# A hybrid encoder layer: own tokens and C projections loaded first, split products of 256 columns in one place of PSUM, convolution read from PSUM

### What is the reference?

```python
def causal_depthwise_conv(u, w, bias):
    k_taps = w.shape[0]
    seq = u.shape[1]
    up = jnp.pad(u, ((0, 0), (k_taps - 1, 0), (0, 0)))
    out = bias + w[0] * up[:, 0:seq]
    for k in range(1, k_taps):
        out = out + w[k] * up[:, k:k + seq]
    return out
...
    proj = x @ w_in
    z, xbc, dt, q, k, v, ga, gb = jnp.split(proj, IN_SPLITS, axis=-1)

    xbc = jax.nn.silu(causal_depthwise_conv(xbc, conv_w, conv_b))
    xs, bm, cm = jnp.split(xbc, (SSD_D_INNER, SSD_D_INNER + SSD_GROUPS * SSD_STATE), axis=-1)
    dt = jax.nn.softplus(dt.astype(F32) + dt_bias.astype(F32))
```

### What was edited?

The x of the core's own tokens comes as an array of its own and is the first transfer; the first load of weights is one chunk, then come the pack and, after two more loads, the x window. One wide chunk stands first, then the eight C chunks alternate with wide chunks, each C followed by its convolution; x is split after the fourth. The tall products write one place of 256 columns with three matmuls of 256. The first tap and the bias of the convolution are applied by ScalarE as it reads PSUM, and VectorE adds the other taps from PSUM; the bank is free when the convolution is done. `conv_index` numbers the convolutions in their new order. The number of wide chunks up to the end of the tall groups stays 112.

```diff
-FIRST_LIGHTS = 6
-LIGHTS = [13, 13, 13, 13, 12, 12, 11, 11]
+LIGHTS = [12, 12, 12, 12, 12, 12, 12, 11]
...
-    lights(FIRST_LIGHTS)
-    add("x_split")
+    lights(1)
+    for g in range(SSD_GROUPS):
+        lights(1)
+        add("tall", g, 1, chunk=True)
+        add("convolve", g, 1)
+        if g == SSD_GROUPS // 2 - 1:
+            add("x_split")
...
-            add("tall", g, f, chunk=True)
-
             following = {0: (g, 2), 1: None, FEATS - 1: (g + 1, 0)}.get(f, (g, f + 1))
+            if f != 1:
+                add("tall", g, f, chunk=True)
             if f and following and following[0] < SSD_GROUPS:
                 add("tall_split", *following)
-            add("convolve", g, f)
+            if f != 1:
+                add("convolve", g, f)
...
-    lone = set(range(total - len(LAST_COLS) - 1, total))
+    lone = {0} | set(range(total - len(LAST_COLS) - 1, total))
...
-            sp_eng.dma_start(pack[:], a["pack"]).then_inc(consts_landed, 16)
-            sp_eng.dma_start(x_raw[:].rearrange("p n k t -> p (n k t)"), a["x_win"]).then_inc(x_landed, 16)
+            sp_eng.dma_start(x_own[:].rearrange("p k t -> p (k t)"), a["x_own"]).then_inc(x_own_ready, 16)
...
+                if n == 0:
+                    sp_eng.dma_start(pack[:], a["pack"]).then_inc(consts_landed, 16)
+                if n == 2:
+                    sp_eng.dma_start(x_raw[:].rearrange("p n k t -> p (n k t)"), a["x_win"]).then_inc(x_landed, 16)
...
-                        pe.matmul(bank, hi[:, cols], x.rearrange("p o t -> p (o t)"),
-                                  start=m == 0 and k == 0, stop=False, skip_group_check=True)
+                        pe.matmul(bank[:, 0:SEQ], hi[:, cols], x[:, 0, :], start=m == 0 and k == 0, stop=False)
+                        pe.matmul(bank[:, 0:SEQ], hi[:, cols], x[:, 1, :], start=False, stop=False)
                         mm = pe.matmul(bank[:, 0:SEQ], lo[:, cols], x[:, 0, :],
-                                       start=False, stop=m == 1 and k == KT // 2 - 1, skip_group_check=True)
+                                       start=False, stop=m == 1 and k == KT // 2 - 1)
...
-                n = FEATS * g + f
-                if n < 2:
-                    pe.wait_ge(kv_taken, n + 1)
-                else:
-                    pe.wait_ge(proj_taken, n - 1)
+                n = conv_index[g, f]
+                if n in (SSD_GROUPS, SSD_GROUPS + 1):
+                    pe.wait_ge(kv_taken, n - SSD_GROUPS + 1)
+                elif n > 1:
+                    pe.wait_ge(conv_done, n - 1)
...
-                elif kind == "dt_sum":
-                    wait_chunk(act, chunk_of["dt",])
-                    A(low[0:SSD_HEADS, 0, :], y_ps[0:SSD_HEADS, SEQ:], ACT.Copy).then_inc(dt_low, 1)
...
-                    if f != 1:
-                        wait_chunk(act, chunk_of["tall", g, f])
-                        A(low[:, n % 2, :], tall_ps[:, n % 2, SEQ:], ACT.Copy).then_inc(low_copied, 1)
+                    wait_chunk(act, chunk_of["tall", g, f])
+                    A(conv[:, n % 2, 0:size], tall_ps[:, n % 2, begin:begin + size], ACT.Identity,
+                      bias=feat[:, F_BIAS + col:F_BIAS + col + 1],
+                      scale=feat[:, F_CONV + CONV_TAPS * col + 3:F_CONV + CONV_TAPS * col + 4]).then_inc(tap_done, 1)
...
-                    V.tensor_tensor(proj[:], tall_ps[:, n % 2, 0:SEQ], low[:, n % 2, :], ALU.add).then_inc(proj_taken, 1)
-                dve.wait_ge(proj_taken, n + 1)
-                if n >= 2:
-                    dve.wait_ge(conv_act, n - 1)
-                size = OWN if f == 1 else SEQ
-                begin = REACH if f == 1 else 0
-                link(V.tensor_scalar(conv[:, n % 2, 0:size], proj[:, begin:begin + size], taps[3], bias, ALU.mult, ALU.add))
+                n = conv_index[g, f]
+                dve.wait_ge(tap_done, n + 1)
                 for tap in (2, 1, 0):
                     back = 3 - tap
                     if f == 1:
-                        acc, u = conv[:, n % 2, 0:OWN], proj[:, tap:tap + OWN]
+                        acc, u = conv[:, n % 2, 0:OWN], tall_ps[:, n % 2, tap:tap + OWN]
                     else:
-                        acc, u = conv[:, n % 2, back:SEQ], proj[:, 0:SEQ - back]
+                        acc, u = conv[:, n % 2, back:SEQ], tall_ps[:, n % 2, 0:SEQ - back]
                     ins = V.scalar_tensor_tensor(acc, u, taps[tap], acc, ALU.mult, ALU.add)
```

More of the change, by code:

```diff
@@ L342, in hybrid_trunk @@
         cb = sbuf("cb", 2, OWN)
-        low = sbuf("low", 2, SEQ)
-        proj = sbuf("proj", SEQ)
+        dt_proj = sbuf("dt_proj", SEQ)
         conv = sbuf("conv", 2, SEQ)
         b_act = sbuf("b_act", 2, SEQ)
-        c_act = sbuf("c_act", 2, OWN)
+        c_act = sbuf("c_act", SSD_GROUPS, OWN)
         x_act = sbuf("x_act", 2, SEQ)
@@ L398, in hybrid_trunk @@
         kz_zeroed = sem("kz_zeroed")
-        low_copied, proj_taken = sem("low_copied"), sem("proj_taken")
+        tap_done = sem("tap_done")
         conv_done, conv_act = sem("conv_done"), sem("conv_act")
-        dt_low, dt_summed = sem("dt_low"), sem("dt_summed")
+        dt_summed = sem("dt_summed")
         alog_exp, sp_arg, sp_exp, steps_ready = sem("alog_exp"), sem("sp_arg"), sem("sp_exp"), sem("steps_ready")
@@ L471, in wait_half_free @@
                 wait_chunk(eng, split_chunks[index - 1][1])
+        conv_index = {details: n for n, details in enumerate(s[3] for s in steps if s[0] == "convolve")}
         def hidden_round(r):
@@ L561, in wide_chunk @@
                 last = k == WIDE_CHUNKS[w] - 1
-                if w == W_Q and k == 0:
-                    pe.wait_ge(x_own_ready, 1)
                 if k == 0 and w >= 2 and w not in (W_O, W_O + 1, W_DOWN, W_DOWN + 1):
@@ L650, in tall_chunk @@
                 split_products(bank, P, "tall", g, f)
+            pe.wait_ge(x_own_ready, 16)
             for kind, c, t, details in steps:
@@ L662, in _ @@
                     for m in range(2):
-                        mm = pe.transpose(turn(t)[:, SSD_HEADS * m:SSD_HEADS * (m + 1)], proj[0:SSD_HEADS, P * m:P * (m + 1)],
+                        mm = pe.transpose(turn(t)[:, SSD_HEADS * m:SSD_HEADS * (m + 1)], dt_proj[0:SSD_HEADS, P * m:P * (m + 1)],
                                           ident[0:SSD_HEADS, 0:SSD_HEADS])
@@ L666, in _ @@
                 elif kind == "kv":
+                    if details[0] == 0:
+                        pe.wait_ge(conv_done, SSD_GROUPS)
                     for m in range(2):
@@ L704, in _ @@
                     g = details[0]
-                    pe.wait_ge(conv_act, FEATS * g + 2)
+                    pe.wait_ge(conv_act, conv_index[g, 0] + 1)
                     begin_turn(t)
                     for m in range(2):
-                        mm = pe.matmul(turn(t)[:, OWN * m:OWN * m + OWN], b_act[:, g % 2, P * m:P * m + P], c_act[:, g % 2, :],
+                        mm = pe.matmul(turn(t)[:, OWN * m:OWN * m + OWN], b_act[:, g % 2, P * m:P * m + P], c_act[:, g, :],
                                        start=True, stop=True)
@@ L712, in _ @@
                     g, f = details
-                    pe.wait_ge(conv_act, FEATS * g + f + 3)
+                    pe.wait_ge(conv_act, conv_index[g, f + 2] + 1)
                     turn_tiles(t, [x_act[:, f % 2, P * m:P * m + P] for m in range(2)])
@@ L817, in _ @@
                     g, f = details
-                    n = FEATS * g + f
-                    if f != 1:
-                        wait_chunk(act, chunk_of["tall", g, f])
-                        A(low[:, n % 2, :], tall_ps[:, n % 2, SEQ:], ACT.Copy).then_inc(low_copied, 1)
+                    n = conv_index[g, f]
                     size = OWN if f == 1 else SEQ
+                    begin = REACH if f == 1 else 0
+                    col = FEATS * g + f
+                    wait_chunk(act, chunk_of["tall", g, f])
+                    A(conv[:, n % 2, 0:size], tall_ps[:, n % 2, begin:begin + size], ACT.Identity,
+                      bias=feat[:, F_BIAS + col:F_BIAS + col + 1],
+                      scale=feat[:, F_CONV + CONV_TAPS * col + 3:F_CONV + CONV_TAPS * col + 4]).then_inc(tap_done, 1)
                     if f == 0:
@@ L825, in _ @@
                     elif f == 1:
-                        dst = c_act[:, g % 2, :]
+                        dst = c_act[:, g, :]
                     else:
                         dst = x_act[:, f % 2, :]
-                    if f < 2 and g >= 2:
+                    if f == 0 and g >= 2:
                         wait_turn(act, turn_of["scores_cb", g - 2])
@@ L1036, in _ @@
             dve.wait_ge(consts_landed, 16)
-            dve.wait_ge(x_landed, 16)
-            V.tensor_copy(x_own[:], x_raw[:].rearrange("p n k t -> p (n k) t")[:, :, SEQ - OWN - REACH:SEQ]).then_inc(x_own_ready, 1)
             for kind, c, t, details in steps:
                 if kind == "dt_sum":
-                    dve.wait_ge(dt_low, 1)
```

(5 more changed lines are left out.)

### What does the profiler show before the change?

One profiled execution on the slowest core, in us unless ns is written; L12 is line 12 of the kernel. 1 busy time (PEld: TensorE's weight loads), 2 busy tenths in 40 slices (PEclk: granted clock), 3 DMA queues, 4 the chain that ended last, 5 costly groups with the idle time before them and its releaser, 6 DMA issues.

```text
span 973.9 us, 10642 instructions; the slowest of 8 cores (6.7 to 973.9 us)
## 1 busy us (share of the span) xinstructions
PE 858.1 (88%) x4520; PEld 451.9 (46%) x4520; DVE 328.4 (34%) x524; ACT 233.0 (24%) x332; POOL 46.4 (5%) x97
## 2 busy tenths in 40 slices
PE   3898999999999899999999998879777777777776
PEld 1455666665666576666666643322222222332222
DVE  2355645646647248555574621010000000000001
ACT  2344423534444325442342410001000000000000
POOL 1000000000000000000000000000000000000000
PEclk9999999999999979999999999979999999999998
DMA  8999798887797858888878899999999999999994
GB/s 359 424 428 413 286 340 343 329 333 294 306 366 282 324 192 332 307 341 313 321 296 335 332 397 430 426 404 426 429 427 428 430 427 427 427 428 429 427 428 179
DMA packets 25183, 354.57 MB, mean 364 GB/s; under 512 B 2800, under 2 KB 2800, under 8 KB 3504
## 3 DMA queue, kind: packets, MB, share of 16 engines
q1 hardware_dynamic: 13392, 186.38, 47.1%
q0 software_dynamic: 11744, 167.52, 42.9%
HBM read 353.36 MB, written 0.52 MB: 363 GB/s over the span
## 4 chain that ended last, share of the span: by engine, by line
PE 61%; DMA 33%; DVE 3%; issue 1%; ACT 1%; SPq 0%; DVEq 0%
DMA ring_sb<-weights 33%; PE wide_ps L589 28%; PE tall_ps L626 15%; PE tall_ps L628 7%; PE tall_ps L646 3%; PE turn_ps L548 1%; PE y_ps L727 1%; PE tall_ps L673 1%; PE tall_ps L674 1%; PE turn_ps L701 1%; PE tall_ps L675 1%; DVE w_lo_sb L1087 1%; ACT w_hi_sb L804 0%; PE turn_ps L745 0%; PE y_ps L626 0%
## 5 line engine op out<-in xcount | busy, mean ns | idle before, releaser
L626 PE MATMUL tall_ps<-x_hl_sb,w_hi_sb 128*128 128x512 f32 x640 | 232.8, 406 | 4.1 <-DVE w_lo_sb L1087 3.9
L589 PE MATMUL wide_ps<-ring_sb,x_t_sb 128*64 128x512 f32 (+1 forms) x768 | 163.2, 569 | 43.8 <-DMA ring_sb<-weights 41.9
L628 PE MATMUL tall_ps<-x_hl_sb,w_lo_sb 128*128 128x256 f32 x640 | 180.3, 282 | 0.0
L1087 DVE TENSOR_TENSOR w_lo_sb<-ring_sb,w_hi_sb 128x1024 fp32r<-128x1024 f32 (+1 forms) x98 | 117.6, 1214 | 178.0 <-ACT w_hi_sb L804 177.5
L589 PE MATMUL wide_ps<-ring_sb,x_own_sb 128*64 128x512 f32 x640 | 148.7, 606 | 18.0 <-DMA ring_sb<-weights 18.0
L626 PEld LDWEIGHTS tall_ps<-x_hl_sb,w_hi_sb 128*128 128x128 f32 x640 | 121.0, 189 | 64.1 <-issue 35.3
L804 ACT ACTIVATE w_hi_sb<-ring_sb 128x1024 fp32r<-128x1024 f32 (+1 forms) x98 | 100.9, 1047 | 117.0 <-PE tall_ps L628 63.2
L589 PEld LDWEIGHTS wide_ps<-ring_sb,x_t_sb 128*64 128x64 f32 x768 | 52.0, 138 | 151.2 <-DMA ring_sb<-weights 73.9
L628 PEld LDWEIGHTS tall_ps<-x_hl_sb,w_lo_sb 128*128 128x128 f32 x640 | 121.6, 190 | 0.0
L589 PE MATMUL wide_ps<-ring_sb,hidden_t_sb 128*64 128x512 f32 (+2 forms) x368 | 81.7, 592 | 22.4 <-DMA ring_sb<-weights 22.4
L589 PEld LDWEIGHTS wide_ps<-ring_sb,x_own_sb 128*64 128x64 f32 x640 | 42.9, 138 | 98.9 <-issue 94.3
(11 more groups left out here) (165 smaller groups left out, 520.9 us busy)
## 6 DMA issues: line engine op xcount, KB each, us to landing
ring_sb<-weights SPq DMA_DIRECT2D x85, 2048.0 KB, 17.9
ring_sb<-weights POOLq DMA_DIRECT2D x79, 2048.0 KB, 16.3
x_raw_sb<-x_win SPq DMA_DIRECT2D x1, 2048.0 KB, 8.3
ln_par_sb<-ln_rows SPq DMA_DIRECT2D x1, 2048.0 KB, 17.3
ring_sb<-weights SPq DMA_DIRECT2D x1, 1600.0 KB, 25.0
ring_sb<-weights SPq DMA_DIRECT2D x1, 1024.0 KB, 19.3
ring_sb<-weights POOLq DMA_DIRECT2D x1, 1024.0 KB, 17.7
ring_sb<-weights POOLq DMA_DIRECT2D x1, 512.0 KB, 13.7
```

Of the source, the lines that this page charges most:

```text
L589: mm = pe.matmul(wide(w)[OWN * j:OWN * j + OWN, first:first + n], stationary(w, PER * k + i), weights[:, at:at + n], start=k == 0 and i == ...
L626: pe.matmul(bank, hi[:, cols], x.rearrange("p o t -> p (o t)"), start=m == 0 and k == 0, stop=False, skip_group_check=True)
L628: mm = pe.matmul(bank[:, 0:SEQ], lo[:, cols], x[:, 0, :], start=False, stop=m == 1 and k == KT // 2 - 1, skip_group_check=True)
L1087: V.tensor_tensor(lo_of(chunk_of[chunk])[:, cols], weights[:, cols], w_hi[:, m, 0:n].bitcast(F32), ALU.subtract).then_inc(lo_done, 1)
```

### How long did it take before?

| what | before |
|---|---|
| time, median of 3 runs (lowest to highest) | 982.36 us (976.63 to 983.52) |
| the profiled execution's own time | 975.63 us |
| span of its slowest core | 973.9 us |
| PE, DVE, ACT busy | 858.1, 328.4, 233.0 us |
| chain that ended last | PE 61%, DMA 33%, DVE 3% |
| HBM read, mean rate | 353.36 MB, 363 GB/s over the span |
| first transfers: pack, x window, first load of weights | 434.5, 2048.0, 2048.0 KB |
| C chunks (8): busy PE | 33.6 us in 256 matmuls |
| tall and dt products: busy PE, by width | 512 columns: 232.8 us in 640; 256 columns: 180.3 us in 640 |
| VectorE add of the halves, first tap on VectorE, copy of the low half on ScalarE, mean of one | 419, 413, 371 ns |

### What did the forecast say?

The prediction took TensorE to set the pace until about 650 us, with the tail moving along. Its terms, 7 + 4 - 2 + 3 = 12 us saved, gave 970 us, range 960 to 980.

### Did it help?

Slower: a run takes 1.6% more time than it did.

The kernel became slower: a median of 995.11 us (991.47 to 1006.17, 4 runs) against 982.94 us before (976.63 to 984.47, 4 runs), a ratio of 1.016 with a 95% interval of 1.011 to 1.021 (the two medians alone give 1.012; whether it is 2% is not settled by so few runs). The prediction was 970 us, 960 to 980. The profiled execution took 995.22 us, and that of the kernel before 975.63 us, a little less than any of its timed runs. All ratios, and all medians of single cores further down, leave out executions in which the cores ran longer at a lower clock for no reason of the kernel.

A forecast was written before the change was run, and what follows sets the result against it.

The forecast's parts named there:

- Where the pace is set: Until about 650 us: TensorE sets the pace, busy for 509.6 of 530 us; what its path loses or gains moves the tail.
- The start, 7 us saved: Kernel's beginning: the first matmul needs a third of the bytes and starts near 9 us instead of 16.29, 7 us saved.
- C chunks let the ring fill, 4 us saved: First chunks: C with wide chunks make TensorE slower than loads; part of 11.1 us of weight waits goes, 4 us saved.
- Two us lost for dt and B: Last C chunk's convolution stands ahead of dt's split, and each B chunk has one C chunk less cover: 2 us lost.
- work on VectorE nearly worthless: Until about 650 us: work taken from VectorE and ScalarE, busy half of it or less, is worth almost nothing.
- Products, 3 us saved: Split products: three matmuls of 256 columns replace 512 + 256, over 640 pairs; 3 us saved.
- the stated bounds: Split products: three at 0.33 to 0.36 us against 0.35 per pair, over 640 pairs, between 9 us saved and 6 lost.
- The feared 0.38 us: Split products: third weight load not hidden, each triple takes 0.38 us; 640 add 19 us, giving 990 us; slower had 0.07.

### Why was the prediction wrong?

The kernel was forecast to gain 12 us and lost 12 to 16. The main cause is the new order of transfers and chunks. With the new order and first transfers but the old products and convolution, the kernel took 1.0099 times as long as before (1.0053 to 1.0144); with the new products and convolution in the old order 1.0053 times (1.0017 to 1.0090); with both 1.016. The intervals of the two parts overlap, so two thirds for the order is a rough share. By the profiles, the stretch up to the B chunk of group 0 is 5.0 us longer for the same work, and group 0 is 1.7 to 4.1 us longer on three cores and 13.1 us on the slowest.

- **Where the pace is set.** The prediction took TensorE as the bound up to 650 us, the tail as merely following. That holds behind group 0: groups 1 to 7 differ by 0.2 us in the mean, the tail by 1.2 us. It does not hold for the first 50 us, where the weights come at 426 to 431 GB/s before and after, no slower than in the tail.
- **The start, 7 us saved: the step that failed.** The first matmul did come at 8.6 instead of 16.3 us. But its worth was counted in full, although the DMA already ran at 431 GB/s from 16 to 29 us in the kernel before. With only the first transfers changed, TensorE also began at 8.7 us, waited 7.1 us behind its first chunk, and was 0.9 to 1.0 us later than before when group 0 began on two cores, and 3.5 and 11.3 us on the two that met late loads; the kernel took 1.0049 times as long as before. The same bytes had to land.
- **C chunks let the ring fill, 4 us saved: failed.** The waits for weights that this was to shorten, 11.1 us from 20 to 650 us in the profile before, were taken for waits that a fuller ring at the start would shorten. Most of them lie behind the last group, at 563 to 650 us:

```profile
PE wide_ps L589 <- DMA ring_sb<-weights: 9.3, 6, 3.0
```

Up to 200 us they were 0.5 us. In the new kernel the waits from 20 to 650 us are 11.8 to 16.9 us, where they were 11.1 to 12.4. The x window stands between the third and the fourth load, so the fourth load comes late: TensorE reached the sixth chunk at 29 to 32 us whether it began its first chunk at 8.6, 9.3 (with its waits filled by idle matmuls) or 14.6 us (held back until its second load). From there, six pairs of a wide and a C chunk of 5.6 us each, 3.2 us for the split of dt and 5.8 us of dt give 72 us at the earliest for the first keys and values. The order before, plus the 35.3 us moved ahead, gives 37.2 + 35.3 = 72.5 us. Even at full clock the new start was worth nothing.
- **The clock, in no term.** The first keys and values came at 76.8 to 78.1 us, 4 to 6 us later than that. Most of it is TensorE's clock behind short waits. It is not the first stretch at 1.2 GHz, behind a wait of 2.2 to 2.4 us at 12 us, though a C chunk takes 7.1 us there instead of 3.8: the core that was spared it reached the sixth chunk at 30.5 us, two that had it for 10.2 us at 30.6 us, and the fourth, with 13.7 us, at 32.2 us. The later ones cost time. Behind waits of 1.8 to 4.6 us for weights a wide chunk took 3.0 to 3.4 us instead of 1.9, and behind the wait ahead of dt the products of dt took 7.1 to 8.3 us, where they take 5.8 at full clock; two cores also waited 1.8 and 1.9 us for weights at 49 us. With TensorE's waits filled by idle matmuls, the first C chunk took 3.8 us and the low clock came behind the next wait instead: the core that had it for 3.4 us began the keys and values at 77.3 us, those that had it for 13.7 to 17.1 us at 81.6 to 83.0 us. The Trainium skill, "TensorE: Matmul & The Clock Gate", section "What's actually happening", says that 1.2 GHz is the default and that activity releases it; the traces agree, as the first wide chunk behind the idle beginning took 3.6 us and later ones 1.9.
- **Two us lost for dt and B: right in kind, too small.** The wait ahead of dt grew from 1.8 to 3.2 us. The wait behind B of group 0 grew from between 0.8 and 1.8 us to between 3.9 and 4.7 us on three cores, because a chain on VectorE that takes 12.4 us lost 3.7 us of its cover. With the C chunk of group 0 put back behind B, the wait was 0.9 us. The prediction called work on VectorE nearly worthless for its busy share; in group 0 its chain ended last.
- **Products, 3 us saved: wrong sign, small size.** The pair took 0.35 us, the three take 0.36 us (0.12 each instead of the 0.11 that the narrow one took behind a wide one); a tall chunk takes 6.02 instead of 5.92 us, 4 us over 41 of them. This is inside the stated bounds (of which the better one was added up wrongly: 0.02 us over 640 pairs is 13 us, not 9). With the products and convolution alone, the median spans of the four cores rose by 3.5 to 6.9 us. The feared 0.38 us did not come.
- **The slowest core.** In the profile of the new kernel it waited 13.0 us for a load of which one sixteenth landed 20 us behind the rest. Such loads are not new: in the profile before, one sixteenth of a load came 16 to 17 us behind the rest on two cores, and one of them waited 4.7 us for it. In 18 further runs of the kernel before, one core had a median span of 982.5 us and the other three 965.0 to 972.8 us. Late loads were also met with the products alone and with a C chunk put back (a wait of 16.2 us). So the 26 us by which this core's span grew between the two profiles overstate the change. Whether the new order makes late loads likelier or dearer stays open, and so does why one DMA engine falls behind.

How the order's part divides between the first transfers and the early C chunks is open as well. The first transfers alone took 1.0049 times as long as before (1.0010 to 1.0088), and the early C chunks were never run without them.

### What carries over to other kernels?

Before crediting an earlier start, look at the DMA's rate in the first slices: where it is already at the rate of the memory-bound tail, an earlier first matmul by itself brings no later milestone forward. Before counting on a sum of waits, look at when they fall. Work moved from one stage to another takes its cover along, so look in the stage that it leaves for the longest chain of another engine and compare it with what is left beside it. Short waits of TensorE were often followed by matmuls at half the clock, so price the waits that a new order leaves. And compare each core over many executions, since one profile may or may not hold a late load.

### What did the runs show of the hardware?

- Waits of TensorE of 1.8 to 4.6 us were in most cases followed by stretches at 1.2 GHz of 3.4 to 17.1 us in the records, and of 23.9 us in one case. The length differed between cores that ran the same instructions of the change: 10.2 us on two cores and 13.7 us on a third from 16 us on, and on core 2 none there, behind a wait of 2.2 us, but 6.8 us from 26.7 us on.
- The clock's records do not cover everything: with the new order and the old products, core 0 has none before 40.8 us, and its view shows full clock there, but two C chunks took 7.1 us each between 18 and 36 us.
- In the stretch of products, a matmul of 128 x 256 with its own weight load starts every 0.12 us, and the record of each load lasts 0.19 us: the loads overlap one another.
- One DMA engine of sixteen can be 20 us behind the others while the mean busy share is 1.00 (105 to 124 us on core 6 of the change), and the mean rate, 413 GB/s there, doesn't tell. The kernel before shows the same lag, of 16 to 17 us.
